# Even mixer rebuilt as sixteen overlapping S5 jobs, with the sine product of the scanned states on GpSimd

### What is the reference?

```python
def _s5(u, s0, ...):                      # A: 32 groups of 16 channels, 64 complex states each
    lam_bar = jnp.exp(lam * dt)
    b_bar = ((lam_bar - 1.0) / lam)[:, :, None] * lax.complex(b_re, b_im)
    bu = jnp.einsum('gpc,btgc->btgp', b_bar, ug)            # + lam_bar * s0 for a sampled row
    _, s = lax.associative_scan(_scan_combine, (a, bu), axis=1)
    y = jnp.real(jnp.einsum('gcp,btgp->btgc', c_mat, s)) + d_skip * uf
    g = jax.nn.gelu(y)
    return g * jax.nn.sigmoid(g @ glu_w + glu_b), s[:, t - 1]

def _even_mixer(x, s0, ...):
    z = x @ w_in                          # u_a, u_b, v_b: 512 columns each
    y_a, s_last = _s5(u_a, s0, ...)
    v_n = _layer_norm(v_b, sgu_g, sgu_bn)
    y_b = u_b * _spatial_gate(v_n, sgu_w, sgu_b)   # chunks of 128 positions, 4 heads
    return jnp.concatenate([y_a, y_b], axis=-1) @ w_out, s_last, v_n

# per layer: x = LN(alpha x + mixer(x)); x = LN(alpha x + conv_ffn(x))
```

### Which lines change?

The two halves of S5 become one row of 16 jobs. Beside job s every engine has a "fill": a piece of the other work of the mixer (input products of half 1, v chunks, gates, GLU of half 0, the sampled rows). U and VNT exist once per half. In every job the product with the sine table and the copies of last states run on GpSimd. The setup builds all powers in operations of 2048 or 2304 elements, CM2 is copied from CM1 by two transfers, the diagonal term is added by TensorE, and the phase tables come after half 0's gates, with the cosine formed by ScalarE. The v statistics go in batches. The sampled states are loaded in another layout, in 3 transfers in place of 8, and the output weights and rows are fetched earlier.

```diff
+    def pool_job(pool, st, j):
+
+        z, q1, q2 = ZZ[j % 2], P1[j % 2], P2[j % 2]
+        g4 = slice(4 * j, 4 * j + 4)
+        pool.wait_ge(*S.scan[st, j, 3])
+        was = job_before(st, j, 2)
+        if was:
+            pool.wait_ge(*S.yj[was])
+            if was[0] == 0:
+                pool.wait_ge(*S.pc[was + (1,)])
+        elif j < 2:
+            pool.wait_ge(*S.p_zero[1, 1])
+        pool.tensor_tensor(q2[:, :, 1:129], z, sl4(SIN8, j), ALU.mult).then_inc(*S.dmp(st, j))
+        if st == 1 and j == 0:
+            pool.wait_ge(*S.fs[0])
+        pool.tensor_copy(ZL[:, g4], z[:, :, 127]).then_inc(*S.zl(st, j))
+        if st == 0:
+            pool.wait_ge(*S.dm[st, j, 0])
+            pool.wait_ge(*S.dmp[st, j])
+            pool.tensor_copy(PC1[:, g4], q1[:, :, 128]).then_inc(*S.pc(st, j, 0))
+            pool.tensor_copy(PC2[:, g4], q2[:, :, 128]).then_inc(*S.pc(st, j, 1))
...
+        pool.wait_ge(*S.km[7])
+        pool.wait_ge(*S.cm1[1])
         pool.memset(TOEP, 0.0).then_inc(*S.toep0(0))
-        for st in range(2):
-            if st == 0:
-                pool_x(pool, 1, 0, 9)
+        pool_x(pool, 1, 5, 9)
+        for j in range(8):
+            pool_job(pool, 0, j)
+        for j in range(8):
+            pool_first(pool, j)
+            pool_job(pool, 1, j)
+            if j == 4:
+                pool_out(pool, 0)
 
...
+            sp.dma_start(out=CM2[64 * h:64 * h + 64, :, :], in_=CM1[64 - 64 * h:128 - 64 * h, :, :]
+                         ).then_inc(*S.cm2.dma(h))
...
-            dve.tensor_tensor(CM2[:, :, tau * 16:(tau + 1) * 16], TD, TE, ALU.subtract).then_inc(*S.cm2(tau))
-            dve.wait_ge(*S.cm2[tau])
...
+    def dve_setup_c(dve, hb):
+        g = slice(16 * hb, 16 * hb + 16)
+        lre = LRE[:, g, 0:9].unsqueeze(3).to_broadcast([128, 16, 9, 16])
+        lim = LIM[:, g, 0:9].unsqueeze(3).to_broadcast([128, 16, 9, 16])
+        dve.tensor_tensor(CMF[:, g], powers(C1, hb, 9), lre, ALU.mult).then_inc(*S.cmf0(hb))
+        small(dve, TDC, powers(C2, hb, 9), lim, ALU.mult)
+        dve.wait_ge(*S.cmf0[hb])
+        dve.scalar_tensor_tensor(CMF[:, g], CMF[:, g], -1.0, TDC, ALU.mult, ALU.subtract).then_inc(*S.cmf(hb))
+        dve.wait_ge(*S.cmf[hb])
...
+    def pe_fill(pe, s):
+
+        units = UNITS(1)
+        if s == 0:
+            pe_a(pe, 1, 0, 5)
+        elif s == 1:
+            pe_a(pe, 1, 5, 9)
+        elif s == 2:
+            pe_u(pe, 1)
+        elif s == 3:
+            pe_yt(pe, 0, 0)
+            pe_v(pe, 1, 0)
+            pe_v(pe, 1, 1)
+        elif s == 4:
+            pe_v(pe, 1, 2)
+            pe_v(pe, 1, 3)
+            pe_v(pe, 1, 4)
+        elif s == 5:
+            pe_yt(pe, 0, 1)
+            for u in units[0:3]:
+                pe_unit(pe, 1, *u)
+        elif s == 6:
+            for u in units[3:6]:
+                pe_unit(pe, 1, *u)
+            pe_gtok(pe)
+        elif s == 7:
+            for u in units[6:12]:
+                pe_unit(pe, 1, *u)
+            pe_yt(pe, 0, 2)
+        elif s == 9:
+            pe_yt(pe, 0, 3)
+        elif s == 10:
+            pe_glu(pe, 0, 0)
+        elif s == 11:
+            pe_glu(pe, 0, 1)
+        elif s == 12:
+            pe_yt(pe, 1, 0)
+            pe_sample_state(pe)
+        elif s == 13:
+            pe_sample_y(pe)
+        elif s == 14:
+            pe_yt(pe, 1, 1)
+            pe_sample_glu(pe)
+        elif s == 15:
+            pe_yt(pe, 1, 2)
 
...
     def pe_even(pe):
         pe.wait_ge(*S.identb[0])
-        pe_x(pe, 0)
-        pe_a(pe, 0)
+        pe_x(pe, 0, 0, 8)
+        pe_v(pe, 0, 0)
+        pe_a(pe, 0, 0, 8)
         pe_u(pe, 0)
-        pe_setup(pe)
-        pe_half(pe, 0)
-        pe_x(pe, 1)
-        pe_a(pe, 1)
-        pe_yt(pe, 0, 3)
-        pe_u(pe, 1)
-        pe_glu(pe, 0)
-        pe_half(pe, 1)
+        pe_setup_bm(pe)
+        pe_v(pe, 0, 1)
+        pe_rowsum(pe)
+        pe_setup_k(pe)
+        for u in UNITS(0):
+            pe_unit(pe, 0, *u)
+        pe_x(pe, 1, 0, 9)
+        pe_xj(pe, 0, 0)
+        for s in range(16):
+            if s == 8:
+                pe_swap(pe, 0)
+            if s:
+                pe_yj(pe, (s - 1) // 8, (s - 1) % 8)
+            if s < 15:
+                pe_xj(pe, (s + 1) // 8, (s + 1) % 8)
+            pe_fill(pe, s)
+        pe_swap(pe, 1)
+        pe_yj(pe, 1, 7)
         pe_yt(pe, 1, 3)
+        pe_glu(pe, 1, 0)
+        pe_glu(pe, 1, 1)
         pe.wait_ge(*S.fs[1])
         bk = take_e(pe, ("fst",), "fst", (0,))
         pe.transpose(bk[:32, 0:128], ZINIT, ident).then_inc(*S.fst_tr(0))
-        pe_glu(pe, 1)
-        pe_sample(pe)
 
     def pe_out_ab(pe, st):
...
-        dve.tensor_tensor(q2[:, :, 1:129], z, sl4(SIN8, j), ALU.mult).then_inc(*S.dm(st, j, 1))
-        dve.tensor_copy(ZL[:, g4], z[:, :, 127]).then_inc(*S.zl(st, j))
-        if st == 0:
-            dve.wait_ge(*S.dm[st, j, 1])
-            dve.tensor_copy(PC1[:, g4], q1[:, :, 128]).then_inc(*S.pc(st, j, 0))
-            dve.tensor_copy(PC2[:, g4], q2[:, :, 128]).then_inc(*S.pc(st, j, 1))
...
+        dve_setup_poles(dve)
+        dve_setup_b(dve, 0)
+        dve_setup_b(dve, 1)
+        dve.wait_ge(*S.wst_tri[3])
+        dve.tensor_copy(WST, WST32).then_inc(*S.wst(0))
+        dve_v_stats(dve, 0, 0)
+        dve_setup_c(dve, 0)
+        dve_v_scale(dve, 0, 0)
+        dve_setup_c(dve, 1)
+        dve_v_stats(dve, 0, 1)
+        dve_bias(dve)
+        dve_v_scale(dve, 0, 1)
+        for u in UNITS(0):
+            dve_gate(dve, 0, *u)
+        dve_setup_phase(dve, 0)
+        dve_setup_phase(dve, 1)
+        dve.wait_ge(*S.km[7])
+        for i in range(2):
+            dve.memset(P1[i][:, :, 0:1], 0.0).then_inc(*S.p_zero(i, 0))
+            dve.memset(P2[i][:, :, 0:1], 0.0).then_inc(*S.p_zero(i, 1))
+        dve_md(dve, 0, 0)
+        for s in range(16):
+            if s < 15:
+                dve_md(dve, (s + 1) // 8, (s + 1) % 8)
+            if s == 8:
+                dve_carry(dve, 0)
+            dve_job(dve, s // 8, s % 8)
+            dve_fill(dve, s)
+        dve_carry(dve, 1)
+        dve_glu(dve, 1, 0)
+        dve_glu(dve, 1, 1)
 
     def dve_out_ab(dve, st):
+        if st == 0:
+            dve.wait_ge(*S.sn_out[1])
         dve_project(dve, st, "mix", 0, lambda i: X32R[i] if st else XROWS[i],
                     lambda i: dve.wait_ge(*S["xrow%d" % i][st]))
 
```

More of the change, by code:

```diff
@@ L379, in build_program @@
     ZZ = [W_.take([128, 4, 128]) for _ in range(2)]
-    TT = [W_.take([128, 4, 128]) for _ in range(2)]
+    SAMPLE_W = W_.w
+    W_ = Region(SAMPLE_W + 1024)
     P1 = [W_.take([128, 4, 129], BF16) for _ in range(2)]
@@ L383, in build_program @@
     U_W = W_.w
-    U = W_.take([128, 32, 128], BF16)
+    U = [W_.take([128, 32, 128], BF16), slots[2].rearrange("p (a b) -> p a b", a=32)]
     UT_W = W_.w
@@ L390, in build_program @@
     AS = W_.take([NS, 512], BF16)
+    BNV = [W_.take([128, 64]) for _ in range(2)]
     assert W_.w <= XB_W
+    XST = [view(UT_W + 512 * i, [128, 1024], BF16) for i in range(4)] + [XST4]
     V_ = Region(STG_W)
@@ L396, in build_program @@
     G32 = V_.take([128, 4, 1024])
-    XST_W = V_.w
-    XST = [view(UT_W + 512 * i, [128, 1024], BF16) for i in range(4)] + [XST4]
     assert V_.w <= STG_W + 6144
-    M_ = Region(G32_W)
-    VNT = M_.take([128, 9, 512], BF16)
+    VNT = [view(G32_W, [128, 8, 512], BF16), view(UT_W, [128, 8, 512], BF16)]
+    M_ = Region(G32_W + 2048)
+    LNG = M_.take([NS, 512])
+    LNB = M_.take([NS, 512])
+    W00 = M_.take([NS, 512])
+    B0 = M_.take([NS, 512])
+    assert M_.w <= V_.w
+    M_ = Region(YM_W)
     VT = M_.take([NS, 512])
@@ L405, in build_program @@
     GATE = M_.take([128, 512])
[L406 to L411, removed]
     SGB = M_.take([128, 4, 128])
+    assert M_.w <= YM_W + 4 * NCOL // 2
+    M_ = Region(GAB_W + 512)
     TAU = M_.take([128, 128])
@@ L441, in build_program @@
     assert I_.w <= SIG_W + 1024
[L442 to L453, removed]
+    PHI = view(X32_W, [128, 16, 128])
+    BMT = view(YM_W, [128, 32, 8, 16])
+    TDB = view(TOEP_W, [128, 16, 8, 16])
+    CMF = view(CM2_W, [128, 32, 9, 16])
+    assert CM2_W + 32 * 9 * 16 <= GAB_W + 512
+    I_ = Region(COS_W)
+    TDC = I_.take([128, 16, 9, 16])
+    WST32 = I_.take([128, 4, 128])
+    TAUI = I_.take([128, 128])
+    DI = I_.take([16, 32, 16])
+    assert I_.w <= COS_W + 4096
     I_ = Region(STG_W)
@@ L469, in build_program @@
     SIGS = K_.take([128, 4, NS])
-    assert K_.w <= U_W
+    assert K_.w <= SAMPLE_W + 1024
     K_ = Region(UT_W)
-    TQ = [K_.take([128, 32, NS]) for _ in range(2)]
-    SNS = K_.take([128, 32, NS])
+    S0R = K_.take([128, 4, 192])
+    SNS = K_.take([128, 512])
     Y32S = K_.take([NS, 512])
     assert K_.w <= SIG_W
+    SNT = view(UT_W, [128, 4, 128])
     F_ = Region(STAGE)
@@ L1452, in r4, with job_before, pool_x @@
         return bk.rearrange("p (a b) -> p a b", a=4)
-    def pool_x(pool, st, lo=0, hi=9):
+    def job_before(st, j, back):
```

(189 more changed lines are left out.)

701 lines of the change are left out of this document (300 added, 401 removed).

### Where does the old version spend its time?

How to read it: one execution, slowest core, us unless ns; L and a number is a source line. 1 busy time by engine, 2 the same in 40 slices (tenths; PEclk the granted TensorE clock), 3 DMA queues, 4 the chain that set the end, 5 groups by cost and what they waited for, 6 DMA issues and landing times.

```text
span 1888.2 us, 30777 instructions; the slowest of 8 cores (1866.2 to 1888.2 us)
## 1 busy us (share of the span) xinstructions
PE 1551.7 (82%) x9248; PEld 830.3 (44%) x9349; DVE 1081.5 (57%) x2255; ACT 879.2 (47%) x2173; POOL 73.1 (4%) x181
## 2 busy tenths in 40 slices
PE   2536685678999997768999977999999775799997
PEld 1323443443444443324444434666446422466643
DVE  7847448437665441386664466777343458577735
ACT  3421451436554331476554136666243258666621
POOL 2000000000010000000000000000000000000000
PEclk9867797669999999979999988999999888899999
DMA  9210111334866009405766234655704760366371
GB/s 162 28 13 1 18 34 40 65 119 79 134 108 117 1 29 210 103 1 104 130 120 131 101 106 81 122 114 102 29 3 113 173 149 1 81 118 117 58 42 57
DMA packets 58281, 156.45 MB, mean 83 GB/s; under 512 B 23931, under 2 KB 24187, under 8 KB 48681
## 3 DMA queue, kind: packets, MB, share of 16 engines
q0 software_dynamic: 17888, 93.89, 29.8%
q1 hardware_dynamic: 40233, 60.60, 13.8%
HBM read 231.82 MB, written 18.07 MB: 132 GB/s over the span
## 4 chain that ended last, share of the span: by engine, by line
PE 60%; DVE 16%; DMA 9%; issue 7%; ACT 5%; SPq 3%; DVEq 1%; ACTq 0%; POOLq 0%
PE bank L957 16%; PE bank L962 15%; PE bank L981 15%; DMA arena<-gsd 3%; PE bank L1185 2%; DMA gsd<-arena 2%; DVE arena L1998 2%; PE bank L909 2%; PE bank L1159 2%; PE bank L1164 2%; DVE arena L819 1%; DVE arena L2229 1%; SPq L1085 1%; PE bank L1680 1%; DMA cfs<-arena 1%
## 5 line engine op out<-in xcount | busy, mean ns | idle before, releaser
L957 PE MATMUL bank<-arena 128*128 128x512 bf16 (+2 forms) x1744 | 344.5, 340 | 4.7 <-ACT arena L771 2.2
L962 PE MATMUL bank<-arena 128*128 128x512 bf16 (+2 forms) x1748 | 344.3, 339 | 2.2 <-DVE arena L1049 1.6
L981 PE MATMUL bank<-arena 128*128 128x512 bf16 (+1 forms) x1465 | 323.4, 380 | 1.8 <-issue 0.2
L1057 DVE SCALAR_TENSOR_TENSOR arena<-arena 128x512 f32<-128x512 f32 (+2 forms) x220 | 141.9, 645 | 191.8 <-ACT arena L1023 190.9
L962 PEld LDWEIGHTS bank<-arena 128*128 128x128 bf16 x1760 | 172.8, 98 | 138.9 <-issue 5.5
L957 PEld LDWEIGHTS bank<-arena 128*128 128x128 bf16 x1760 | 172.3, 98 | 139.4 <-issue 7.0
L981 PEld LDWEIGHTS bank<-arena 128*128 128x128 bf16 (+1 forms) x1496 | 145.4, 98 | 174.2 <-issue 1.7
L1018 ACT COPY arena<-bank 128x512 f32<-128x512 f32 (+2 forms) x220 | 110.4, 502 | 225.4 <-PE bank L957 225.3
L795 DVE SCALAR_TENSOR_TENSOR arena<-arena,bank 128x512 f32<-128x512 f32 (+1 forms) x136 | 91.0, 685 | 191.9 <-PE bank L981 168.3
L783 ACT ACTIVATE bank<-arena 128x512 f32<-128x512 f32 (+1 forms) x136 | 81.3, 597 | 169.4 <-DVE arena L816 106.0
L1023 ACT ACTIVATE arena<-bank,arena 128x512 f32<-128x512 f32 (+2 forms) x220 | 154.9, 704 | 0.0
(11 more groups left out here) (252 smaller groups left out, 1815.0 us busy)
## 6 DMA issues: line engine op xcount, KB each, us to landing
arena<-w_gu POOLq DMA_DIRECT2D x44, 1024.0 KB, 10.2
arena<-w_dn POOLq DMA_DIRECT2D x44, 512.0 KB, 12.7
arena<-gsd SPq DMA_DIRECT2D x48, 263.0 KB, 8.5
arena<-xp SPq DMA_DIRECT2D x16, 512.0 KB, 8.0
arena<-lngb SPq DMA_DIRECT2D x8, 1024.0 KB, 10.3
arena<-w_inc POOLq DMA_DIRECT2D x8, 1024.0 KB, 10.0
yp<-arena SPq DMA_DIRECT2D x16, 512.0 KB, 2.7
gsd<-arena SPq DMA_DIRECT2D x16, 263.5 KB, 10.6
```

The lines of the kernel that those rows point to most:

```text
L957: ins = pe.matmul(gb[:, :n], sv[:, k, j * 128:(j + 1) * 128], XB[:, k, c0:c0 + n], start=k == 0, stop=k == 7)
L962: ins = pe.matmul(ub[:, :n], sv[:, k, 256 + j * 128:256 + (j + 1) * 128], XB[:, k, c0:c0 + n], start=k == 0, stop=k == 7)
L981: ins = pe.matmul(bk, HID[:, k, c:c + n], WDN[:, k, h * 512:(h + 1) * 512], start=k == 0, stop=k == NH - 1)
L1057: dve.scalar_tensor_tensor(aa[:, :p], g[:, 1:1 + p], colP(fcw + NH + hj), aa[:, :p], ALU.mult, ALU.add).then_inc(*S.tap1(st, l, r))
```

### How fast was the old version?

| | before |
|---|---|
| median of 3 runs | 1887.22 us (1886.66 to 1892.26) |
| the profiled execution, its own time | 1889.73 us |
| its span (slowest core, core 6) | 1888.2 us |
| spans of the 8 cores | 1866.2 to 1888.2 us |
| TensorE busy | 1551.7 us, 82% of the span |
| VectorE busy | 1081.5 us, 57% |
| ScalarE busy | 879.2 us, 47% |
| GpSimd busy | 73.1 us, 4% |
| granted TensorE clock, mean of core 6 | 0.913 |

### Faster or slower?

The kernel now needs 4.9% less time.

The kernel after takes 1798.27 us (median; 1796.56 to 1799.14 but for one run in which a die was held at a lower clock, and such runs are left out of every ratio) against 1889.74 us before in the same comparison: a ratio of 0.9512, with a 95% interval of 0.9494 to 0.9531.

What follows compares the result with a forecast made beforehand. The prediction took serial hand-overs, not a full engine, to bound the mixer: gains of 20, 12, 20 and 25 us make 77, less 20 given back, net 57 us, so 1830 us, between 1806 and 1858 us.

Steps and rivals of the forecast that it cites:

- Hand-overs in series, not a full engine, bound the mixer: Even mixer, first 400 us: TensorE busy 228 us, VectorE 240 us; serial hand-overs set the time.
- Half of the 40 us of idle before the S5 outputs is filled: S5 jobs: projections of the second half fill half of TensorE's 40.0 us wait before the outputs, 20 us gained.
- 20 us are given back: Ring of the 16 jobs: a GpSimd product slower than VectorE's 685 ns lengthens every lap by 1.2 us.
- the case against the change: S5 jobs: GpSimd's product takes about 5 us, costing 80 us, ending about 1890 us; slower by over 0.3%: 0.04.
- CM2's 16.6 us leave VectorE: Setup: the 24 VectorE operations that build CM2, 692 ns each, become two transfers, taking 16.6 us off VectorE.
- The lag products' wait: TensorE before the lag products: the wait for the last power of C shrinks by 20 of 26.4 us.
- the gap at 120 to 140 us: Setup, Toeplitz transfers and first v chunk in series, TensorE and VectorE nearly idle: the gap closes, 12 us gained.
- The sampled rows leave the path: Before the output projection: the sampled rows, alone on the path there, go under the S5 jobs, 25 us gained.
- All after the mixer is unchanged: From the output projection on: it starts near 341 us instead of 397.92 and everything after stays the same.
- the setup gave 36 for 32: Setup: 32 us forecast, from the lag products' wait (20 us) and the gap at 120 to 140 us (12 us).

Runs made afterwards that it cites:

- the four changes: The kernel after with sine product and CM2 on VectorE, half 1's work in a block ahead of the jobs, sampled rows last: ratio 0.9802 to before.

### Why was the prediction right in direction and too small?

The forecast was faster by 57 us, to 1830; measured are 91.5 us, to 1798.27 (ratio 0.9512, 0.9494 to 0.9531), below the range of 1806 to 1858. **The main cause is that half 1's input products, v chunks and gates now run beside the S5 jobs of half 0.** With that work put back into a block ahead of the jobs the kernel lost 44 us of the 91 (the output projection started at 343.2 us in place of 299.9, against 395.9 before): the work costs 64.7 us in a block alone, and 41.9 of them were hidden beside the jobs. The second cause is VectorE's shorter setup: with CM2 alone built by 24 VectorE operations again, the projection started 18.2 us later and the time rose by about 17. Third, the sampled rows: put back at the end in their new form they take 14.5 us where they took 28.2, and the projection then starts 9.7 us later.

Point by point:

- *Hand-overs in series, not a full engine, bound the mixer.* Right: TensorE's idle time before the projection fell from 171.9 to 90.4 us, its work by 15.9 us, at a granted clock of 0.85 in place of 0.78.
- *Half of the 40 us of idle before the S5 outputs is filled, 20 us.* This is the step that failed most. The wait on that line did fall by 17.3 us, from 40.0 to 22.7, but it was the wrong measure: it priced the overlap by the wait on one line of the old trace. What an overlap gives is the work that finds room beside the ring of each job (input product, scan, output product, next input product): 41.9 us. The old idle was spread over the input products, v chunks, gates and outputs of both halves, 171.9 us in all.
- *20 us are given back, as a GpSimd product lengthens each of 16 laps of the ring by 1.2 us.* Failed. No row of the old trace had such a product on GpSimd; it took 1.78 us against 0.69, and not the 5 us of the case against the change, but a lap with no other work beside it grew only from 7.64 to 8.16 us, and where a lap has such work, VectorE's relief makes up for it. With the product back on VectorE the projection started 3.0 us later, not sooner.
- *CM2's 16.6 us leave VectorE.* The size was right, but the sum had no term of its own for it. In the setup it is on the path in full (18.2 us for the 16.6 and their hand-overs), in the jobs hardly at all (3.0 us for the sine product).
- *The lag products' wait, 20 of 26.4 us, and the gap at 120 to 140 us, 12 us.* Right in kind: the waits before the lag products went from 26.4 us to 0 and before the v chunks from 17.1 to 1.4 us. CM2's share is inside these terms, so they are not independent of it.
- *The sampled rows leave the path, 25 us.* The size was about right at the projection's start (23.4 us, the sum of the two that follow), the reason half right: 13.7 us are their new form (8 transposes for 64, loads that came early). Put back at the end in that form, they delay the projection by 9.7 us, but the first transposes of projected rows, which wait for the projection's constants, by only 1.4. That is in part luck: the constants' fetch, behind the sampled rows in that kernel and behind the last states' store in the new one, began near 314.4 us in both. With the constants fetched ahead of the GLU these transposes came 7.8 us earlier and the time fell by another 6.6.
- *All after the mixer is unchanged.* Not at once: the projection starts 96.0 us earlier, but 5.1 of them are lost to the wait for its constants, and its first transposes come 90.9 us earlier. From there on it is right within 1 us: the time is 91.5 us less.

In one sum, at the projection's start, where 57 us were forecast and 96.0 measured: the setup gave 36 for 32 (18.2 of CM2 by a run, and 18 that are left over by subtraction and put here), the sampled rows 23.4 for 25, the overlap 43.3 for 20, GpSimd's product 3.0 for minus 20, and 10 come off because the gains are not independent (undone together, the four changes cost 64.2 us, and singly 74.2). Two terms hold the error: the overlap was 23 us too low and GpSimd's product, for which 20 were given back, 23 us too dear.

The four changes account for 64.2 of the 96.0 us by runs. Of the other 31.8, 13.7 are the form of the sampled rows by the traces. The last 18 us were not taken apart; the larger setup operations, the v statistics in batches, the order of the setup and half 0's own v chunks and gates, now ahead of the jobs, may share them.

### What carries over to other kernels?

When a ring of dependent steps leaves an engine idle, price the overlap by the independent work that fits beside the ring (its cost alone, less what the laps grow by), not by the idle time on the one line that waits. Taking work off an engine is worth what that engine delays there: near the full amount in a stage where it sets the pace (18 us for CM2), next to nothing where it waits itself (3 us for the sine product). After removing a tail, look at what the next stage waits for: here constants fetched behind a small store hid a part of the gain.

### What did the hardware show?

A small store took seven times as long to land in company. The last states' store and the constants that wait for it (KB, median us from issue to landing), before and after:

```profile
arena<-convst SPq DMA_DIRECT2D x1, 128.0 KB, 7.0
...
saip<-arena SPq DMA_DIRECT2D x1, 8.0 KB, 1.4
```

```profile
arena<-convst SPq DMA_DIRECT2D x1, 128.0 KB, 2.1
...
saip<-arena SPq DMA_DIRECT2D x1, 8.0 KB, 10.0
```

The 8 KB store landed after 1.4 us before and after 10.0 us in the new kernel, where the projection's weights and rows are being fetched at the same time (193 GB/s in the last 15 us before the projection). With this store ahead of the GLU of half 1 it still took 11.02 us. It stands behind row loads of 512 KB in the same list of transfers; whether that or the shared traffic delays it was not tested.

GpSimd and VectorE got into each other's way, but seldom. The GLU's last product (duration ns min/median/max) in after, and with the sine product on VectorE; then one of the long ones on VectorE's timeline, and GpSimd beside it:

```profile
L2384 DVE TENSOR_TENSOR arena<-arena x16: 679/692/1753, 241.1 to 301.6; 128x512 bf16<-128x512 f32 x16
```

```profile
L2388 DVE TENSOR_TENSOR arena<-arena x16: 684/691/693, 251.1 to 310.0; 128x512 bf16<-128x512 f32 x16
```

```profile
241.06 2.35 DVE L2384 TENSOR_TENSOR arena<-arena 128x512 bf16<-128x512 f32 x2
```

```profile
240.49 1.78 POOL L1482 TENSOR_TENSOR arena<-arena 128x512 bf16<-128x512 f32 x1 [6.29 <-DVE arena L2352]
242.22 0.65 POOL L1485 COPY arena<-arena 128x4 f32<-128x4 f32 x1
```

With GpSimd at work a product took up to 1753 ns in place of 692, and GpSimd's copy of 4 elements 0.65 us in place of 0.18; without it the longest was 693. The Trainium skill, "SBUF — State Buffer", section "Who interferes with whom", says that a VectorE instruction with two SBUF inputs contends with a GpSimd instruction that reads SBUF; the trace agrees, as the stretched products (two inputs in SBUF, up to 1753 ns) are of that kind. The cosine product, also of that kind, runs beside GpSimd's product in every job at 692 to 695 ns; as the GpSimd product never ran without it, how much of its 1779 ns is waiting can't be told here. The Trainium skill, "GPSIMD Engine Reference", section "3.1 Elementwise — side-by-side cycle accounting", has a two-input addition of 2048 fp32 elements at 1.96 times VectorE's time; this product of 512 elements took 2.6 times (1779 against 685 ns).
